# First feature tile behind each norm worked in two halves of the tokens

## The diff under test

The first tile goes in two halves of 288 tokens (`t1`, `t2`) through scaling, adding, rounding and low part; each half has its own count on the semaphores. Scaling and adding of the halves alternate on VectorE. ScalarE's copies to `R` wait for the second half's scaling. TensorE makes the products of tile 0 for the first half of all three jobs, then for the second half. For `pre1` only rounding, low part and products are split.

```diff
--- before.py
+++ after.py
@@ -393,7 +393,7 @@
         NORMS = ("pre1", "post1", "pre2", "cvar", "post2", "pre3", "post3", "pre4", "post4")
         rooted, spread = sem("rooted"), sem("spread")
 
-        PER_NORM = {"squared": KT, "recip": 1, "summed": KT - 1, "hi": KT, "ready": KT, "scaled": KT, "done": KT}
+        PER_NORM = {"squared": KT, "recip": 1, "summed": KT - 1, "hi": KT + 1, "ready": KT + 1, "scaled": KT + 1, "done": KT + 1}
 
         def normed_to(s, x, count):
 
@@ -897,7 +897,7 @@
                 act.wait_ge(spread, NORMS.index(name) + 1)
                 if name.startswith("post"):
 
-                    act.wait_ge(*normed_to(name, "scaled", 1))
+                    act.wait_ge(*normed_to(name, "scaled", 2))
                 elif name in ("pre1", "pre4"):
                     act.wait_ge(normed, 1 if name == "pre1" else KT + 1)
                 nc.scalar.activation(R[:, 0:HALF], spread_of(name, 0), ACT.Copy)
@@ -913,11 +913,13 @@
             def pre_norm(post, pre, g, job, kind="plain", dst=n, ahead=None, behind_first=None):
 
                 for t in range(KT):
-                    if post:
-                        act.wait_ge(*normed_to(post, "done", t + 1))
-                    elif t == 3:
-                        prepare(1)
-                    nc.scalar.activation(dst[:, 0, t], h[:, t], ACT.Copy, scale=gain[g][t]).then_inc(sums[pre]["hi"], 1)
+
+                    for half in (t1, t2) if t == 0 else (slice(0, T),):
+                        if post:
+                            act.wait_ge(*normed_to(post, "done", 1 if half == t1 else t + 2))
+                        elif t == 3:
+                            prepare(1)
+                        nc.scalar.activation(dst[:, 0, t, half], h[:, t, half], ACT.Copy, scale=gain[g][t]).then_inc(sums[pre]["hi"], 1)
                     if t == 0 and not post:
                         prepare(0)
                     if t >= 4:
@@ -1525,9 +1527,12 @@
 
             def low_part(pre, g, t, dst=n):
 
-                dve.wait_ge(*normed_to(pre, "hi", t + 1))
-                V.scalar_tensor_tensor(out=dst[:, 1, t], in0=h[:, t], scalar=gain[g][t], in1=dst[:, 0, t].bitcast(F32),
-                                       op0=ALU.mult, op1=ALU.subtract).then_inc(sums[pre]["ready"], 1)
+                for half in (t1, t2) if t == 0 else (slice(0, T),):
+                    dve.wait_ge(*normed_to(pre, "hi", 1 if half == t1 else t + 2))
+                    V.scalar_tensor_tensor(out=dst[:, 1, t, half], in0=h[:, t, half], scalar=gain[g][t],
+                                           in1=dst[:, 0, t, half].bitcast(F32), op0=ALU.mult, op1=ALU.subtract)\
+                        .then_inc(sums[pre]["ready"], 1)
+
             def post_norm(post, g, pre=None, gpre=None, dst=n, behind=None):
 
                 reciprocal(post)
@@ -1535,21 +1540,25 @@
                     prepare(pl.base[behind][0] + 2)
                 dve.wait_ge(spread, NORMS.index(post) + 1)
                 def scaled(t):
-                    dst, by = (f[:, t], R[:, :]) if t else (halves(f[:, t]), spread_over(post))
-                    V.scalar_tensor_tensor(out=dst, in0=dst, scalar=gain[g][t], in1=by,
+                    V.scalar_tensor_tensor(out=f[:, t], in0=f[:, t], scalar=gain[g][t], in1=R[:, :],
                                            op0=ALU.mult, op1=ALU.mult).then_inc(sums[post]["scaled"], 1)
 
-                def added(t):
-                    dve.wait_ge(*normed_to(post, "scaled", t + 1))
-                    V.tensor_tensor(h[:, t], h[:, t], f[:, t], ALU.add).then_inc(sums[post]["done"], 1)
+                def added(t, half=slice(0, T)):
+                    dve.wait_ge(*normed_to(post, "scaled", 1 if half == t1 else t + 2))
+                    V.tensor_tensor(h[:, t, half], h[:, t, half], f[:, t, half], ALU.add).then_inc(sums[post]["done"], 1)
+
+                def first():
+                    for i, half in enumerate((t1, t2)):
+                        V.scalar_tensor_tensor(out=f[:, 0, half], in0=f[:, 0, half], scalar=gain[g][0], in1=spread_of(post, i),
+                                               op0=ALU.mult, op1=ALU.mult).then_inc(sums[post]["scaled"], 1)
+                        added(0, half)
 
                 def low(t):
                     if pre:
                         low_part(pre, gpre, t, dst)
 
 
-                scaled(0)
-                added(0)
+                first()
                 wait_freed(dve, post)
                 scaled(1)
                 low(0)
@@ -2254,10 +2263,10 @@
 
         @block.tensor
         def _(pe):
-            def job_products(J, u, X, kt):
+            def job_products(J, u, X, kt, pieces=(0, 1)):
 
                 for k, (wi, xi) in enumerate(PRODUCTS):
-                    for half in range(2):
+                    for half in pieces:
                         ins = pe.matmul(slot(u)[:, half, 0:HALF], weights(J)[:, wi, kt], X(xi, kt, half),
                                         start=kt == 0 and k == 0, stop=kt == KT - 1 and k == len(PRODUCTS) - 1)
                 if kt == KT - 1:
@@ -2386,11 +2395,11 @@
 
                 J, u = pl.base[name]
 
-                def part(i, t):
-                    if t == 0:
+                def part(i, t, pieces=(0, 1)):
+                    if t == 0 and 0 in pieces:
                         wait_slot(pe, u + i)
                         pe.wait_ge(wlo, prepared(J + i) + 1)
-                    job_products(J + i, u + i, half_of(src), t)
+                    job_products(J + i, u + i, half_of(src), t, pieces)
 
 
                 wait_slot(pe, u)
@@ -2398,10 +2407,15 @@
                     pe.matmul(slot(u)[:, 0, 0:P], ident[:, :], ident[:, :], start=True, stop=True)
 
                 along, left = order
+                for half in range(2):
+                    pe.wait_ge(*normed_to(pre, "ready", half + 1))
+                    for i, tile in along[0]:
+                        part(i, tile, (half,))
                 for t in range(KT):
-                    pe.wait_ge(*normed_to(pre, "ready", t + 1))
-                    for i, tile in along[t]:
-                        part(i, tile)
+                    if t:
+                        pe.wait_ge(*normed_to(pre, "ready", t + 2))
+                        for i, tile in along[t]:
+                            part(i, tile)
                     if pre == "pre1" and t == 5:
                         small_inputs()
                     pe.wait_ge(*normed_to(pre, "squared", t + 1))
```

## The program it belongs to

```python
def rms_norm(x, g):
    y = x * lax.rsqrt(jnp.mean(x * x, axis=-1, keepdims=True) + EPS)
    return y * g

h = x + 0.5 * rms_norm(ffn(rms_norm(x, g_pre)), g_post)      # ffn1
h = h + rms_norm(mix(rms_norm(h, g_pre)), g_post)            # token mixing
h = h + rms_norm(attend(rms_norm(h, g_pre)), g_post)         # memory cross-attention
y = h + 0.5 * rms_norm(ffn(rms_norm(h, g_pre)), g_post)      # ffn2
```

## Where the time went without the edit

| | before |
|---|---|
| median time, us | 1590.16 |
| profiled execution: time, span, us | 1588.43, 1586.7 |
| TensorE busy, share of span | 1553.4 us, 98% |
| VectorE, ScalarE busy | 79%, 53% |
| granted clock, mean | 0.995 |
| chain that ended last: TensorE, VectorE, ScalarE | 82%, 13%, 2% |
| TensorE's wait for low parts `n`, `mid` (L1529), in all | 0.9 us x2, 1.8 us x3 |

### Its profile

One profiled execution on the slowest core, in us unless ns is written; L12 is line 12 of the kernel. 1 busy time (PEld: TensorE's weight loads), 2 busy tenths in 40 slices (PEclk: granted clock), 3 DMA queues, 4 the chain that ended last, 5 costly groups with the idle time before them and its releaser, 6 DMA issues.

```text
span 1586.7 us, 28958 instructions
## 1 busy us (share of the span) xinstructions
PE 1553.4 (98%) x11664; PEld 1503.5 (95%) x11664; DVE 1261.0 (79%) x1661; ACT 834.2 (53%) x1524; POOL 389.4 (25%) x287
## 2 busy tenths in 40 slices
PE   8999999999999989999999999999999999999997
PEld 7999999999999979998989869899999999999997
DVE  5888888988889896999354532797888889888985
ACT  5555565555655564642553433555555556465554
POOL 2122433423334220000010110012243342433423
PEclk9999999999999999999999999999999999999998
DMA  5132323232332332223353552113232332323221
GB/s 182 54 107 81 106 82 107 83 105 83 104 101 86 107 115 72 96 74 122 107 183 110 189 181 82 54 54 107 84 104 90 98 96 91 100 88 107 80 80 61
DMA packets 121460, 159.12 MB, mean 100 GB/s; under 512 B 3645, under 2 KB 98449, under 8 KB 121320
## 3 DMA queue, kind: packets, MB, share of 16 engines
q1 hardware_dynamic: 115744, 138.16, 27.5%
q0 software_dynamic: 5488, 19.10, 3.5%
q10 hardware_dynamic: 96, 0.02, 0.0%
HBM read 152.22 MB, written 5.40 MB: 99 GB/s over the span
## 4 chain that ended last, share of the span: by engine, by line
PE 82%; DVE 13%; issue 2%; ACT 2%; POOL 1%; DMA 1%; SPq 0%; DVEq 0%; ACTq 0%; POOLq 0%
PE slot L2465 57%; PE slot L2261 16%; DVE f L2048 4%; PE slot L2307 2%; PE slot L2289 1%; PE slot L2706 1%; PE slot L2727 1%; PE slot L2763 1%; PE slot L2313 1%; DVE wp L1509 1%; DVE f L1539 1%; POOL raw L763 1%; DMA raw<-in_ffn_w_gate_dram 1%; DVE f L2055 1%; DVE q L1694 1%
## 5 line engine op out<-in xcount | busy, mean ns | idle before, releaser
L2465 PE MATMUL slot<-nb,wu 128*128 128x288 f32 x4704 | 635.1, 295 | 0.3 <-ACT slot L1043 0.3
L2465 PEld LDWEIGHTS slot<-nb,wu 128*128 128x128 f32 x4704 | 629.6, 188 | 0.8 <-ACT slot L1043 0.5
L2465 PE MATMUL slot<-mo,wu 128*128 128x288 f32 x2688 | 369.2, 296 | 5.7 <-DVE f L1930 4.1
L2465 PEld LDWEIGHTS slot<-mo,wu 128*128 128x128 f32 x2688 | 361.1, 188 | 8.6 <-DVE f L1930 4.6
L763 POOL TENSOR_TENSOR raw<-raw,q 128x512 f32<-128x512 f32 x88 | 134.7, 1531 | 683.5 <-DVE q L1694 509.8
L1703 DVE TENSOR_TENSOR wu<-q,wu 128x1024 fp32r<-128x1024 f32 x86 | 140.8, 1637 | 12.3 <-ACT wu L1007 12.1
L768 POOL TENSOR_TENSOR raw<-raw 128x512 f32<-128x512 f32 x88 | 118.1, 1342 | 126.2 <-DVE wu L1708 126.2
L2261 PE MATMUL slot<-mid,wp 128*128 128x288 f32 x960 | 134.2, 299 | 4.3 <-DVE wp L1509 2.0
L2261 PEld LDWEIGHTS slot<-mid,wp 128*128 128x128 f32 x960 | 129.7, 190 | 8.4 <-issue 4.4
L2261 PE MATMUL slot<-n,wp 128*128 128x288 f32 x960 | 134.9, 298 | 2.8 <-issue 1.9
L2261 PEld LDWEIGHTS slot<-n,wp 128*128 128x128 f32 x960 | 128.9, 189 | 6.4 <-DVE n L1529 3.8
(11 more groups left out here) (309 smaller groups left out, 2061.0 us busy)
## 6 DMA issues: line engine op xcount, KB each, us to landing
raw<-in_ffn_w_gate_dram SPq DMA_DIRECT2D x32, 1024.0 KB, 5.4
raw<-in_ffn_w_up_dram SPq DMA_DIRECT2D x32, 1024.0 KB, 5.4
raw<-in_ffn_w_down_dram SPq DMA_DIRECT2D x64, 512.0 KB, 4.4
raw<-in_mix_w_in_dram SPq DMA_DIRECT2D x8, 1024.0 KB, 5.6
kring<-in_cache_mem_k_dram POOLq DMA_DIRECT2D x6, 1024.0 KB, 5.3
raw<-in_xattn_w_k_dram SPq DMA_DIRECT2D x4, 1024.0 KB, 5.0
raw<-in_xattn_w_v_dram SPq DMA_DIRECT2D x4, 1024.0 KB, 5.0
raw<-in_mix_w_out_dram SPq DMA_DIRECT2D x4, 1024.0 KB, 5.0
```

The source lines that it names most:

```text
L2465: ins = pe.matmul(dst[:, q, 0:HALF], wu[:, p, wi, unit], x[:, xi], start=begins, stop=bool(ends), skip_group_check=not (start and 0 in pairs))
```

## Forecast, written ahead of the run

TensorE was taken to bound the kernel, waiting behind each post norm for VectorE's low part of tile 1. Delays of 0.77 + 0.52 + 0.80, about 2.1 us, gave 1592.2 us, range 1590.8 to 1593.5 us.

## Timing with the edit

Change in run time: +0.22%.

The kernel became slower by a little: ratio 1.0022, 95% interval 1.0015 to 1.0029, which is about 3.5 us.

The account below looks back on a forecast made before the run.

Parts of the forecast that it names:

- slower by over 0.2%: Whole kernel: half operations save less than the slope says, with extra semaphore time; each norm loses 1.3 us, 1594.1 us; chance 0.13.
- the copies to `R` wait for the second half's scaling: Post norms, tile 0: scaling, adding, scaling take 1.5 us against 0.81; copies some 0.6 us later, about 0.35 in the second.
- 0.77 + 0.52 + 0.80 us on VectorE: The three post norms: delay from later copies plus the split low part, in sum about 2.1 us.
- The half scaling: VectorE, tile 0 of the post norms: about 0.54 us for a half, from 0.06 us less per 64 tokens fewer.
- The split low part: VectorE, tile 0: two half low parts (2 x 0.45 us) in place of one (0.74) add 0.17 us.
- nothing makes the delay up: Behind each post norm: TensorE and VectorE go at nearly the same pace from tile 1's low part on, so delay stays.
- TensorE saves waiting ahead of tile 0: TensorE behind each post norm: only waiting ahead of tile 0 is saved, and it returns ahead of tile 1.
- At `pre1` the first products: Start of `pre1`: the first products wait for weights, so nothing is lost there.

## Afterwards

### Why the prediction was right about the way, and short on the size

The prediction was 1592.2 us, 1590.8 to 1593.5, with 0.13 for slower by over 0.2%; the measured time is 1592.82 us, slower by 0.22%. Inside the range, but beyond the bound that was held unlikely. That it lies inside is in part luck: the forecast added about 2.1 us to 1590.16 us, where the kernel before measured beside it took 1589.34 us; from there the same sum gives 1591.4 us, and the loss was 3.5 us.

- **Main cause, and right: the copies to `R` wait for the second half's scaling.** VectorE's scaling of tile 1 started 2.27 us behind that of tile 0, against 1.70, 1.93 and 1.66 us before in the three norms. The copies came 0.55, 0.33 and 0.62 us later, where 0.6, 0.35 and 0.6 were forecast. With scaling and adding put back whole, and all else left halved, the scaling of tile 1 started 1.65 us behind that of tile 0, and the kernel took 1590.28 us, 0.05% above before in place of 0.22% (its mean clock, 0.9942 against 0.9934, gave some of that back); from the first scaling to the reciprocal of the next post norm it was 241.94 us, as before (241.88), and 242.56 us in the changed kernel.
- **Right in kind, a little too large: 0.77 + 0.52 + 0.80 us on VectorE.** Measured from the first scaling to the products of tile 1: 7.53 us in the changed kernel against 6.85 us in the first and third norm, and 7.53 against 7.06 us in the second (read where only TensorE's products of tile 0 were made whole again, so that no slot is waited for). That is 0.68 + 0.47 + 0.68, 1.83 us. The half scaling took 0.52 us (0.54 was forecast from the slope between 512 and 576 tokens). The split low part was the term that was too large: the two VectorE steps with a whole low part took 1.49 us (tile 1's scaling to tile 2's), with two halves 1.59 us, so 0.10 us (0.12 and 0.06 in the other two norms) and not 0.17 us. The forecast's 0.45 us for a half low part was given without a row; by its own slope a half would take 0.47 us. An adding, from SBUF alone, takes 0.46 us for 288 and 0.76 us for 576 tokens. The Trainium skill (VectorE: DVE Perf Modes, on the TRN2 errata) says that VectorE's operations from SBUF run slower by a fixed cost per instruction; the trace agrees in that half an adding takes more than half its time. The scaling, with one operand from PSUM, does so too: 0.52 us for 288 and 0.81 us for 576 tokens.
- **Right: nothing makes the delay up.** The chain runs through the low part of tile 1 before and after, and goes over to TensorE there, which then has 12 products and a sum a tile. Where the clock stayed up behind the first scaling, the delay was still whole at the next post norm: 242.65 us to its reciprocal with only the products of tile 0 put back whole, and 242.78 us in a changed kernel with extra products to keep TensorE busy, against 241.88 us before. At `pre1` the first products still waited for the weights, 1.69 us in the changed kernel and 1.97 us before.
- **Wrong in a detail: TensorE saves waiting ahead of tile 0.** It saves none. In the second norm, where TensorE has no idle products ahead of tile 0 to fill its wait, the first products started 3.58 us behind the first scaling before and 3.62 us after: the halves' start is eaten by the delay of the scaling and the copies. The finer start gave nothing to pay with. With scaling and adding whole the halves did start the products sooner, 3.01 us behind the first scaling.
- **Missing: TensorE's clock.** The forecast had no term for it. The changed kernel's executions had a mean granted clock of 0.9934, those of before 0.9954 (33 executions measured with the later runs), and by a line through all executions the time moves by 0.94 us for 0.001 of clock: about 1.9 us. In the profiled execution the clock was low in all three norms: the eight products that spread the row of reciprocal roots took 2.00 and 2.17 us in the first and third instead of 1.25 us, and from the first scaling of the second to the next post norm's reciprocal it took 178.73 us, against 177.27 us in a trace of the changed kernel with the clock up there. With products that nobody reads added in TensorE's gaps around the three norms both kernels had 0.9955 or 0.9957, and their means lay 1.5 us apart (standard error 0.6), within error of the 1.83 us of VectorE alone. So of 3.5 us about 1.8 are the delay on VectorE, which the traces show; the rest, about as much, fits the lower clock, as an estimate from that line and not as a measured share.
- **Also missing: slots.** In the second norm jobs 2 and 3 write to slots (places in PSUM) that ScalarE empties first with its copies to `ktok`. The first half of three jobs asks for them sooner, and ScalarE's copies begin later: TensorE waited 0.37 and 0.25 us. At full clock this adds 0.2 us (7.71 us from the first scaling to the products of tile 1, against 7.53 us with the products whole), and halved products alone, in the kernel before, cost no measurable time (ratio 1.0003, interval 0.9995 to 1.0012).

What stays open is why the clock fell more often. In the trace after, the falls of the first and third norm begin within those spreading products (at 575.7 and 1002.3 us), before any changed instruction of that norm, and the unchanged kernel has shown such a fall as well (its spread of the first norm took 2.29 us against 1.25). That the change raises their number rests on the executions' mean clocks, and those of before were not recorded beside the 20 changed ones. Only the second norm offers a step of the change to hold on to, the halved products; the clock fell there in two of the four traces with halved products, the changed kernel's and the one with halved products alone, and in none of the four with whole ones. Their waits for slots can't be all of it: with halved products alone the fall began at 827.0 us, ahead of the end of the one wait for a slot at 827.81 us; and with the products whole again, where nothing waits for slots, the mean clock was still 0.9939, against 0.9954 for the kernel before beside it.

### What to carry to other kernels

Before a first tile is cut in halves to start the next engine sooner, look at what else waits for the whole of it: here the copies that free the engine's next operation waited for both halves, and the second half lay behind an adding that nobody needed yet. A gain at the head of a chain counts only if the step that ends last, here the low part of the second tile, comes sooner as well. Where a kernel's gaps stand near a fall of TensorE's clock, compare mean granted clocks over many executions before a difference of a few us is put down to the code, and measure in the traces between the same two instructions of every kernel: here stretches at full clock agreed within about 0.2 us between traces of like kernels, where single executions of one kernel lay over 4 us apart.

### What the runs showed of the hardware

The granted clock fell in different places from execution to execution of one and the same kernel: the eight products that spread the first post norm's row of reciprocal roots took 1.25 us in one trace of the kernel before and 2.29 us in another, after the same 1.57 us of standing still. The Trainium skill (TensorE: Matmul & The Clock Gate, on what is actually happening) says that the number of slow matmuls at a kernel's start changes from run to run of one kernel; these two traces show the like in the middle of one. Eighteen extra products of the identity, which nobody reads, cost the kernel before nothing that could be measured (1589.23 against 1589.29 us). Where the clock is low decides what it costs: at a mean of 0.995 in both traces, the way from the first products to the first post norm's reciprocal took 559.01 us in a changed kernel with only TensorE's products of tile 0 whole, where the low stretch at the start lay ahead of these products, and 560.00 us in the kernel before, where it lay on them.
